# Convolution inputs as 64 own tokens plus a 32-token lead in strips, moved behind the attention; regrouped weight stream and a shorter state chain

**Trace summary.** How to read it: one execution, slowest core, us unless ns; L and a number is a source line. 1 busy time by engine, 2 the same in 40 slices (tenths; PEclk the granted TensorE clock), 3 DMA queues, 4 the chain that set the end, 5 groups by cost and what they waited for, 6 DMA issues and landing times.

```text
span 703.0 us, 6355 instructions; the slowest of 8 cores (698.3 to 703.0 us)
## 1 busy us (share of the span) xinstructions
PE 612.2 (87%) x2696; PEld 231.1 (33%) x2696; DVE 121.4 (17%) x193; ACT 76.3 (11%) x135; POOL 150.1 (21%) x203
## 2 busy tenths in 40 slices
PE   1776999999999999999999999999987868866675
PEld 0222332333243345334444444333324213211121
DVE  3010331001112000000000001400792751000000
ACT  1030200000200170001130211100000001000000
POOL 5205000001392010600111002970464250000000
PEclk9998999999999999999999999999999999899999
DMA  8999999999999999999998789999999999999995
GB/s 262 339 343 344 330 322 346 348 342 340 318 347 340 344 343 324 276 337 345 345 341 272 268 263 312 345 342 346 343 331 333 344 349 344 331 338 347 343 345 202
DMA packets 32236, 229.79 MB, mean 327 GB/s; under 512 B 4016, under 2 KB 4160, under 8 KB 4688
## 3 DMA queue, kind: packets, MB, share of 16 engines
q1 hardware_dynamic: 31104, 226.86, 95.0%
q10 hardware_dynamic: 896, 0.93, 0.7%
q0 software_dynamic: 208, 1.60, 0.7%
HBM read 229.10 MB, written 0.27 MB: 326 GB/s over the span
## 4 chain that ended last, share of the span: by engine, by line
PE 59%; DMA 35%; DVE 4%; POOL 1%; issue 1%; SPq 1%; POOLq 0%
DMA raw<-in_stream 32%; PE acc L574 25%; PE acc L552 22%; DMA raw<-in_w_out 3%; DVE own_w L1221 2%; PE side L683 2%; PE side L646 2%; PE acc L563 2%; PE side L674 1%; PE acc L559 1%; PE side L736 1%; PE acc L759 1%; POOL own_z L1444 0%; POOL own_t L1445 0%; DVE ys L1231 0%
## 5 line engine op out<-in xcount | busy, mean ns | idle before, releaser
L552 PE MATMUL acc<-raw,xs_prm 128*64 128x512 f32 x960 | 231.6, 609 | 30.8 <-DMA raw<-in_stream 24.7
L552 PEld LDWEIGHTS acc<-raw,xs_prm 128*64 128x64 f32 x960 | 60.2, 137 | 170.2 <-issue 118.6
L574 PE MATMUL acc<-raw,x_own 128*128 128x512 f32 x224 | 113.1, 616 | 0.0
L574 PE MATMUL acc<-raw,m_cols 128*128 128x512 f32 x128 | 61.1, 621 | 10.0 <-DMA raw<-in_stream 10.0
L574 PEld LDWEIGHTS acc<-raw,x_own 128*128 128x128 f32 x224 | 39.6, 191 | 57.7 <-issue 57.2
L574 PEld LDWEIGHTS acc<-raw,m_cols 128*128 128x128 f32 x128 | 23.8, 196 | 46.8 <-issue 42.2
L574 PE MATMUL acc<-raw,x_lo 128*128 128x512 f32 x64 | 34.0, 613 | 1.4 <-DMA raw<-in_stream 1.4
L416 POOL TENSOR_SCALAR stat<-stat 128x2 f32<-128x2 f32 (+2 forms) x5 | 1.0, 196 | 143.8 <-DVE stat L1135 106.5
L1342 POOL TENSOR_TENSOR tab<-decay,cosines 128x512 f32<-128x512 f32 x4 | 5.1, 1264 | 93.2 <-PE side L674 65.3
L1221 DVE TENSOR_TENSOR_SCAN own_w<-ssm_par,own_z 128x64 f32<-128x64 f32 x64 | 24.5, 456 | 0.0
L552 PE MATMUL acc<-raw,y_ssm 128*64 128x512 f32 x64 | 15.5, 604 | 9.0 <-DMA raw<-in_stream 9.0
(11 more groups left out here) (275 smaller groups left out, 469.3 us busy)
## 6 DMA issues: line engine op xcount, KB each, us to landing
raw<-in_stream SPq DMA_DIRECT2D x204, 1024.0 KB, 19.5
raw<-in_w_out SPq DMA_DIRECT2D x8, 1024.0 KB, 23.2
mem_rows<-in_mem SPq DMA_DIRECT2D x1, 2048.0 KB, 19.0
x_rest<-in_x_rest_t SPq DMA_DIRECT2D x1, 1536.0 KB, 28.0
bc<-in_ssm_bc POOLq DMA_DIRECT2D x1, 1536.0 KB, 11.9
xs_prm<-in_x_own_t SPq DMA_DIRECT2D x1, 600.0 KB, 6.7
bias<-line_dram ACTq DMA_DIRECT2D x2, 256.0 KB, 7.0
x_res<-in_x_own ACTq DMA_DIRECT2D x1, 256.0 KB, 9.7
```

Of the source, the lines that this page charges most:

```text
L552: last = pe.matmul(acc[half[h], g.banks[0], :], y[:, i, :], w[h], start=first, stop=final and not g.gate)
L574: last = pe.matmul(acc[:, b, :], a, w[k], start=kt == 0, stop=kt == g.kts - 1)
```

**Old kernel.**

- time, median of 3: 715.14 us (712.4 to 715.63)
- the profiled execution: slowest core's span (first to last instruction): 703.0 us (cores 698.3 to 703.0)
- TensorE (PE) busy: 612.2 us, 87%
- VectorE (DVE), ScalarE (ACT), GpSimd (POOL) busy: 121.4, 76.3, 150.1 us
- moved by DMA: 229.79 MB, mean 327 GB/s
- granted TensorE clock, mean over the core: 0.985 of full speed
- the chain that ended last: PE 59%, DMA 35%, DVE 4%

**Computes.**

```python
(s_u, s_z, c_h, c_b, c_c, c_z, a_q, a_k, a_v, a_z, m_q, m_z) = jnp.split(xn @ w_in[l], split_at, axis=-1)
y_ssm = ssm_branch(s_u, lam_re[l], lam_im[l], log_dt[l], b_re[l], b_im[l], c_re[l], c_im[l],
                   d_skip[l], w_glu[l]) * jax.nn.silu(s_z)
y_conv = conv_branch(c_h, c_b, c_c, conv_w[l]) * jax.nn.silu(c_z)
y_att = swa_branch(a_q, a_k, a_v, attn_q_g[l], attn_k_g[l], sinks[l], rel_bias) * jax.nn.silu(a_z)
y_mem = mem_branch(m_q, memn, w_mem_kv[l], mem_q_g[l], mem_k_g[l]) * jax.nn.silu(m_z)
merged = jnp.zeros_like(x)
for bi, yb in enumerate((y_ssm, y_conv, y_att, y_mem)):
    gate = jax.nn.sigmoid(xn @ w_merge[l, bi] + b_merge[l, bi])
    merged = merged + gate * (yb @ w_branch[l, bi])
x = x + merged @ w_out[l]

def conv_branch(h, bg, cg, conv_w):
    v = cg * h
    # causal depthwise convolution over 3 tokens: token n needs v of n-2, n-1 and n
    yc = lax.conv_general_dilated(v, conv_w[:, None, :], window_strides=(1,),
                                  padding=[(CONV_W - 1, 0)], ...)
    return bg * yc
```

**Patch.** The inputs ch and cc of the convolution were products for 128 tokens; they become a product for the 64 own tokens plus one for the last 32 tokens ahead, in four strips of 32 partitions, each for a quarter of the 1024 columns. They leave the mixed part of the stream and stand as own-like units behind the attention's gates; the convolution itself runs behind the gelu. u's wide units come one in six instead of one in five, the attention's keys and values one in three. The memory branch's products with the probabilities are spread over twice as many tiles, and the histories, the attention and the state chain take fewer tiles. The bytes of the stream stay the same.

```diff
-        self.kind = {"u": "two", "km": "two", "akv": "one", "ch": "one", "cc": "one", "vm": "heads"}.get(name, "own")
+        self.kind = {"u": "two", "km": "two", "akv": "one", "ch": "ahead", "cc": "ahead", "vm": "heads"}.get(name, "own")
...
-HEAVY = [(n, j) for n in ("km", "u") for j in range(2)]
-MIDDLE = [("akv", 0), ("ch", 0), ("cc", 0), ("ch", 1), ("cc", 1)]
+HEAVY = [("km", 0), ("km", 1)]
+WIDE = [("u", 0), ("u", 1)]
+MIDDLE = [("akv", 0)]
 LIGHT = [(n, 0) for n in ("mq", "mz", "cb", "cz", "aq", "az", "sz")]
-LIGHT += [(f"gate{MEM}", 0), (f"gate{MEM}", 1), ("vm", 0), (f"gate{CONV}", 0), (f"branch{MEM}", 0), (f"branch{MEM}", 1)]
-LIGHT += [(f"gate{CONV}", 1), (f"gate{ATT}", 0), (f"gate{ATT}", 1), (f"branch{ATT}", 0), (f"branch{ATT}", 1)]
-LIGHT += [(f"branch{CONV}", 0), (f"branch{CONV}", 1), (f"gate{SSM}", 0), ("ga", 0), ("gb", 0), (f"gate{SSM}", 1)]
+LIGHT += [(f"gate{MEM}", 0), (f"gate{MEM}", 1), (f"gate{ATT}", 0), ("vm", 0), (f"gate{ATT}", 1)]
+LIGHT += [(f"branch{MEM}", 0), (f"branch{MEM}", 1), (f"gate{CONV}", 0), (f"gate{CONV}", 1)]
+LIGHT += [("ch", 0), (f"branch{ATT}", 0), (f"branch{ATT}", 1), (f"gate{SSM}", 0), ("cc", 0)]
+LIGHT += [("ga", 0), ("gb", 0), (f"gate{SSM}", 1), (f"branch{CONV}", 0), (f"branch{CONV}", 1)]
...
-MIDDLE_BEAT = "mlmll"
+WIDE_BEAT = "wlllll"
+MIDDLE_BEAT = "mll"
...
 BANKS = 4
 Y_BANK = 1
+A_BANK = 0
+LEAD = 32
+STRIPS = P // LEAD
+SC = W // STRIPS
...
+    beats = "l" * FIRST + HEAVY_BEAT * len(heavy) + WIDE_BEAT * len(wide) + MIDDLE_BEAT * len(middle)
...
-                g.banks = [(2, 3)[turn % 2] if t < mixed else (2, 3, 0)[turn % 3]]
+                g.banks = [(2, 3)[turn % 2] if ahead else (2, 3, 0)[turn % 3]]
                 turn += 1
+                if g.kind == "ahead":
+                    g.banks.append(A_BANK)
+                    ahead -= 1
...
-        conv_t = ry("conv_t", 2, [P, WT, CHUNK])
...
-        v_rows = ry("v_rows", 14, [P, W])
+        v_rows = ry("v_rows", 14, [P, GC])
+        v_lead = ry("v_lead", 16, [P, SC])
...
+        v_cols = r1("v_cols", 0, [P, WT, CONV_PAD + CHUNK])
+        conv_t = r1("conv_t", 4, [P, WT, CHUNK])
...
+        PM_STEPS = range(PM_AT, PM_AT + 2 * WT, 2)
...
-        HIST_AT = [U_TR + 4 + 6 * b for b in range(4)]
+        HIST_AT = [U_TR + 2 + 5 * b for b in range(4)]
         KV_AT = end("akv") + 2
         SW_Q = max(HIST_AT[3] + 6, KV_AT + 6)
         SW_QK = SW_Q + 3
-        SW_P = SW_QK + 8
+        SW_P = SW_QK + 7
         SW_PV = SW_P + 3
-        SW_Y = SW_PV + 4
-        BU_STEPS = 6
-        SCAN_STEPS = 6
-        BU_AT, ROT_AT, SCAN_AT, X_AT, Y_AT = [SW_PV + 3], [], [], [], []
+        SW_Y = SW_PV + 3
+        BU_STEPS = 4
+        SCAN_STEPS = 5
+        BU_AT, ROT_AT, SCAN_AT, X_AT, Y_AT = [SW_PV + 2], [], [], [], []
         for _r in range(2):
             if _r:
-                BU_AT.append(max(ROT_AT[0] + 4, CV_AT + 5))
-            ROT_AT.append(max(BU_AT[_r] + BU_STEPS + 1, Y_AT[0] + 3 if _r else 0))
-            SCAN_AT.append(ROT_AT[_r] + 4)
+                BU_AT.append(ROT_AT[0] + 4)
+            ROT_AT.append(max(BU_AT[_r] + BU_STEPS, Y_AT[0] + 2 if _r else 0))
+            SCAN_AT.append(ROT_AT[_r] + 3)
             X_AT.append(SCAN_AT[_r] + SCAN_STEPS)
-            Y_AT.append(X_AT[_r] + 2 + _r)
-            CV_AT = max(ROT_AT[0] + 4, end("cc", 1) + 4, SW_Y + 3)
-        assert CV_AT + 5 <= Y_AT[0] + 1
+            Y_AT.append(X_AT[_r] + 2)
         GELU_AT = Y_AT[1] + 3
-        assert PM_AT + WT + 3 <= start("vm"), (PM_AT, start("vm"))
-        assert MA_Y + 2 <= start(f"branch{MEM}") and SW_Y + 3 <= start(f"branch{ATT}")
-        assert CV_AT + 6 <= start(f"branch{CONV}")
+        CV_AT = max(GELU_AT + 2, end("cc") + 3)
...
+                elif g.kind == "ahead":
+                    q = (g.name == "cc") * SC
+                    for part in (("own", "lead") if i % 2 == 0 else ("lead", "own")):
+                        if part == "own":
+                            for h in range(HALVES):
+                                last = pe.matmul(acc[half[h], g.banks[0], :], xs[:, i, :], w[h], start=first, stop=final)
+                        else:
+                            for s in range(STRIPS):
+                                c = s % 2 * SC
+                                last = pe.matmul(acc[s * LEAD:(s + 1) * LEAD, A_BANK, q:q + SC],
+                                                 x_own[:, i, CHUNK - LEAD:CHUNK], w[s // 2][:, c:c + SC],
+                                                 start=first, stop=final)
...
                 if t == CV_AT:
-                    pe.wait_ge(*evacuated("cc", 1))
+                    pe.wait_ge(*evacuated("cc"))
                     pe.wait_ge(*cv_dve.after("bz"))
-                    pe.wait_ge(*ss_dve.after("rot0"))
-                    pe.wait_ge(*sw_act.after("cols"))
-                    for f in range(WT):
-                        pe.transpose(side_flat[:, f * P:(f + 1) * P], v_rows[:, f * P:(f + 1) * P], ident)
-                    cv_pe.inc(rows_to_columns(cb[:, :], acc[:, Y_BANK]), "tr")
+                    pe.wait_ge(*ss_dve.after("rot1"))
+                    pe.wait_ge(*ge_dve.after("ys1"))
+                    rows_to_columns(v_rows[:, :], side[:, 0])
+                    for k in range(2):
+                        last = pe.transpose(side[:, 1, k * P:(k + 1) * P], v_lead[:, k * P:(k + 1) * P], ident)
+                    cv_pe.inc(last, "v")
+                    cv_pe.inc(rows_to_columns(cb[:, :], acc[:, Y_BANK]), "cb")
...
+                if t == CV_AT + 1:
+                    act.wait_ge(*cv_pe.after("v"))
+                    act.wait_ge(*co_pool.after("c"))
+                    lead = side[:, 1, 0:2 * P].rearrange("p (k s n) -> p k s n", k=2, n=LEAD)[:, :, :, LEAD - CONV_PAD:]
+                    cv_act.inc(act.activation(v_cols[:, :, 0:CONV_PAD].rearrange("p (s k) n -> p k s n", k=2), lead,
+                                              ACT.Copy), "v")
+                    cv_act.inc(act.activation(two_halves(v_cols[:, :, CONV_PAD:]), halves_of(side[:, 0, :]), ACT.Copy),
+                               "v")
...
                     if g.name == "cc":
-                        dve.wait_ge(*evacuated("ch", g.j))
-                        ins = dve.tensor_tensor(v_rows[:, s], a, v_rows[:, s], ALU.mult)
+                        dve.wait_ge(*evacuated("ch"))
+                        dve.tensor_tensor(v_rows[:, :], a, v_rows[:, :], ALU.mult)
+                        ins = dve.tensor_tensor(v_lead[:, :], acc[:, A_BANK, SC:2 * SC], v_lead[:, :], ALU.mult)
```

More of the change, by code:

```diff
@@ L35 @@
 HIST = L // CHUNK - 1
+CONV_PAD = 2
 REST = HIST * CHUNK
@@ L118, in plan @@
     parts = lambda names: [(g, i) for g in (Group(*n) for n in names) for i in range(g.units)]
-    heavy, middle, light = parts(HEAVY), parts(MIDDLE), parts(LIGHT)
-    beats = "l" * FIRST + HEAVY_BEAT * len(heavy) + MIDDLE_BEAT * (len(middle) // 2)
+    heavy, wide, middle, light = parts(HEAVY), parts(WIDE), parts(MIDDLE), parts(LIGHT)
+    beats = "l" * FIRST + HEAVY_BEAT * len(heavy) + WIDE_BEAT * len(wide) + MIDDLE_BEAT * len(middle)
     beats += "l" * (len(light) - beats.count("l"))
-    stream = [dict(h=heavy, m=middle, l=light)[b].pop(0) for b in beats]
-    mixed = beats.rindex("m")
-    groups, owner, turn = [], {}, 0
+    stream = [dict(h=heavy, w=wide, m=middle, l=light)[b].pop(0) for b in beats]
+    groups, owner, turn, ahead = [], {}, 0, 2
     for t, (g, i) in enumerate(stream):
@@ L381, in hybrid_block @@
         sw_pe = Steps(sem("sw_pe"), [("q", 1), ("k", 1), ("qk", 1), ("p", 1), ("pv", 1), ("y", 1)])
-        cv_act = Steps(sem("cv_act"), [("cols", 1)])
+        cv_act = Steps(sem("cv_act"), [("v", 2), ("cols", 1)])
         cv_dve = Steps(sem("cv_dve"), [("bz", 1), ("acc", 5), ("y", 1)])
-        cv_pe = Steps(sem("cv_pe"), [("tr", 1)])
+        cv_pe = Steps(sem("cv_pe"), [("v", 1), ("cb", 1)])
         sp_pool = Steps(sem("sp_pool"), [("dt", EXP_STEPS), ("lrdt", 1), ("frac", 10), ("den", 3)])
@@ L394, in hybrid_block @@
         hs_dve = Steps(sem("hs_dve"), [("s", 2)])
-        ss_pe = Steps(sem("ss_pe"), [("bu0", 1), ("y0", 1), ("bu1", 1), ("y1", 1)])
+        ss_pe = Steps(sem("ss_pe"), [("bu0", 1), ("bu1", 1), ("y0", 1), ("y1", 1)])
         ss_dve = Steps(sem("ss_dve"), [(f"{w}{r}", n) for r in range(2) for w, n in (("rot", 4), ("scan", 32), ("x", 2))])
@@ L463, in hybrid_block @@
         SW_QK = SW_Q + 3
-        SW_P = SW_QK + 8
+        SW_P = SW_QK + 7
         SW_PV = SW_P + 3
-        SW_Y = SW_PV + 4
-        BU_STEPS = 6
-        SCAN_STEPS = 6
-        BU_AT, ROT_AT, SCAN_AT, X_AT, Y_AT = [SW_PV + 3], [], [], [], []
+        SW_Y = SW_PV + 3
+        BU_STEPS = 4
+        SCAN_STEPS = 5
+        BU_AT, ROT_AT, SCAN_AT, X_AT, Y_AT = [SW_PV + 2], [], [], [], []
         for _r in range(2):
             if _r:
-                BU_AT.append(max(ROT_AT[0] + 4, CV_AT + 5))
-            ROT_AT.append(max(BU_AT[_r] + BU_STEPS + 1, Y_AT[0] + 3 if _r else 0))
```

(53 more changed lines are left out.)

**After the run.** The edit saved 1.5% of the run time.

The kernel after takes 704.88 us (median of 5, beside 715.14 us for before): a ratio of 0.9854 with a 95% interval of 0.9816 to 0.9893. The change makes it faster by 1.5%, about 10.3 us.

What follows compares the result with a forecast made beforehand. The kernel was taken as a race between weight stream (347 GB/s) and TensorE, which frees buffers too late in two stretches. Of about 18 us lost, 12 were expected back, giving 703 us, range 697 to 713.

Steps and rivals of the forecast that it cites:

- The main cause: Before 440 us: the 32 ch and cc units leave, own units in their stead, 30 us less TensorE work.
- The prices: Moved ch and cc units: about 1.45 us of TensorE each, 0.5 of it strips, under the stream's 1.51 us.
- What was lost in all: Stretches where TensorE frees buffers late: about 18 us lost against a stream of 347 GB/s, 12 expected back.
- lag around the histories: Histories come every five tiles and not six, so some lag stays; 12 of the 18 us expected back.
- the first drop: Stream at 276 GB/s for 20 us because busy TensorE frees buffers late; loses 4.1 us against 347 GB/s.
- The way to the other side: State chain squeezed to 14 and 10 tiles: TensorE waits beyond the ring's about 15 us, about 719 us; slower 0.07.

Runs made afterwards that it cites:

- control: The kernel before, unchanged, profiled once on the second chip, where before takes 707.49 us; its profiled execution took 709.35 us.

**Why the prediction was right, and where its reading was off.**

The forecast was 703 us, 12 us faster, because TensorE work leaves the stretches where it holds up the weight stream. The kernel takes 704.88 us, 10.3 us faster (ratio 0.9854, 0.9816 to 0.9893).

**The main cause** is what was forecast: the convolution's input products stood at 350 to 450 us, together with the histories and the tables of the state branch, and there TensorE freed the buffers of the weight stream too late. In the profile before, the stream moved 297 and 307 GB/s in the two halves of this stretch instead of 343; after, it moves 335 and 336 of 336. With nothing changed but half of these products left out of the kernel before, which takes 30 us of TensorE work out of this place, the stretch ran at 336 and 341 of 340 GB/s and the kernel took 698.82 us beside 707.49. That is 8.7 us of the 10 or so, without any move, any cheaper product or any shorter chain.

**The prices.** A new unit, the product for the 64 own tokens with its four strips, was put at about 1.45 us, of which the strips were an estimated 0.5, under the 1.51 us that the stream was to take for a unit. The strips take 0.50 us. A unit takes 1.44 us where units follow each other (2.87 us for two) and 1.51 where side work stands between them, since the own part then takes 1.01 us; the forecast's sum had this switch in no unit. The stream takes 1.56 us at the 336 GB/s of that profile. The Trainium skill says, in TensorE: Matmul & The Clock Gate, Part 3: Packing small matmuls — row/col tiling, that matmuls on different column groups of the array run at the same time. The trace agrees: with the strips issued twice, the 32 records of 256 columns of two units took 1.86 us, 58 ns a record. A record of 512 columns in a product for 128 tokens costs 0.48 us (1.91 us for four), so one of 256 would cost about 240 ns by itself (an estimate), four times as much. For the time this price did not matter within the noise: with the strips issued twice (1.87 to 1.94 us a unit) the kernel was still 10.6 us faster than before (696.94 us beside 707.49). That the units cost less was no part of the gain that can be measured; that they stand where TensorE has room was.

**What was lost in all** was put at about 18 us, by slices of one core against the stream's best slice, 347 GB/s. Over the eight cores of the same profile and against 343 GB/s it is 16.4 us, and 14.7 us in a control on another chip. Of its 18 us the forecast took 12 back and left 6 as lag around the histories of the state branch, which now follow each other more closely; the measured gain is 10.3 us. The share came out about right, but not for this reason. At 350 to 450 us little is lost any more (0.0 and 1.9 us in two profiles of after, 0.6 with the strips issued twice), so most of the lag that was held back did not come. With the strips issued twice the stream regained 12.7 us, and the time fell by only 10.6. So the total was put too high, the lag that stays too high, and what the time keeps of the stream's gain too high as well. That these three partly cancel is luck, and where the difference of 2 us goes is open.

**The step that failed** is the first drop. The forecast put the 276 GB/s at 280 to 300 us in the profile before down to TensorE alone, like the drops to 266 and 252 at 380 to 420 us. The row that it rested on says otherwise: DMA share 0.99. Were late buffers all of it, the engines would be idle, as at 380 to 420 us, with shares of 0.75 and 0.81. In this slice the attention's bias is loaded. The DMA view of the kernel before for 280 to 300 us:

```profile
DMA packets 847, 5.51 MB, mean 276 GB/s; under 512 B 110, under 2 KB 110, under 8 KB 238
...
q1 hardware_dynamic: 687, 4.99, 84.9%
q10 hardware_dynamic: 160, 0.52, 14.2%
...
raw<-in_stream SPq DMA_DIRECT2D x6, 1024.0 KB, 8.4
bias<-line_dram ACTq DMA_DIRECT2D x2, 256.0 KB, 7.0
```

The bias is 0.52 MB, 9% of the bytes, and takes 14.2% of the engines' time, in packets most of which are under 8 KB. The ring was low as well (tiles landed in 8.4 us, against about 20 when the stream leads), so both causes met. A second profile of before, on another chip, shows the latter plainly: there this slice had 261 GB/s at a share of 0.88, so the engines did idle. The change parts them: u at one in six and the memory products over twice the tiles keep the ring fuller, and the bias's load, now at 300 to 320 us, still shows as the one low slice (297 GB/s at a share of 0.97) but with tiles landing in 13.3 us. With u alone back at one in five the slice fell to 271 GB/s, tiles landed in 9.1 us, and the kernel took 698.44 us beside 696.94 for after with its strips issued twice, on the same chip. So this first drop gave some 1.5 us (that difference, which the noise does not confirm) to 3 us (what the stream lost at 250 to 350 us, 4.4 us in before and 1.3 with the strips issued twice) of the gain, not the full 4.1 that it was put at. Over the eight cores, the slice of 20 us with the bias's load lost 3.4 and 3.9 us in the two profiles of before (285 of 343 and 274 of 340 GB/s), and 1.2 us each in two profiles of after and one with the strips issued twice (315 of 336, 323 of 343, 321 of 340), where tiles landed in 12.4 to 15.4 us. By this estimate about two thirds of the first drop were TensorE's and the rest the load's. A kernel without the load was not run. On small packets the Trainium skill, DMA: Bandwidth & Descriptors, Why small descriptors are slow (HBM only), says that each packet carries a fixed overhead. The trace agrees in direction, 14.2% of the time for 9% of the bytes.

**The way to the other side** was a state chain squeezed into fewer tiles, with TensorE waiting for GpSimd's tail for longer than the ring covers, which was put at 15 us. The wait is there and is short. Two of the waits of TensorE between 440 and 580 us in after, and behind them the one for GpSimd in before:

```profile
PE acc L565 <- DMA raw<-in_stream: 17.7, 16, 1.8
...
PE acc L785 <- POOL own_z L1481: 3.4, 1, 3.4
```
```profile
PE acc L759 <- POOL own_z L1446: 4.0, 1, 4.0
```

It waited 3.4 us for GpSimd, 4.0 us before. The chain that ended last shows why the squeeze cost nothing more:

```profile
490.79 5.79 DVE own_w L1256 x5
...
497.57 10.25 DVE own_w L1256 x27
...
507.96 3.32 POOL own_z L1479
511.28 3.30 POOL own_t L1480
...
514.65 2.68 POOL own_z L1481
...
517.37 2.39 PE acc L785 x48
```

From the first scan to the last subtraction are 26.5 us in seven tiles (21 us of stream); the difference is the wait and some lag, and the stream went on at 331 GB/s at 500 to 520 us. The convolution's work on VectorE, which stood between these scans before, is gone from here. Here a wait of a few microseconds with tiles in the ring was free. No run made it longer, so what the ring covers was not measured.

**What to carry to other kernels.**

In a kernel that streams weights at the memory's rate, judge a stretch by three columns together: GB/s, the DMA share and the time from issue to landing. Low GB/s at a low share with early landings (266 GB/s, 0.75, 5.9 us) is an engine that frees buffers late, and work taken out there gives back what the stream lost there and no more: here 30 us of TensorE work gave 8.7 us. Low GB/s at a nearly full share with later landings (297, 0.97, 13.3 us) is most likely the transfers themselves, and moving the engines' work left it here. At a full share with early landings (276, 0.99, 8.4 us) it can be both, and a profile of another execution may tell (261 at 0.88). Where TensorE had room, a dearer product cost nothing that could be measured, so the place of the work is to be settled before its price; and two kernels are to be compared in executions taken side by side, since the stream's own rate differed by 2% between two profiles here.

**What was not expected of the hardware.**

At 200 to 250 us the undisturbed stream moved 336 to 345 GB/s a core in different profiles of this study, and the level did not go with the kernel: 343 and 340 for before, 336 and 343 for after. All four profiles on the second chip had 340; whether the level belongs to the chip or to the execution is open. At 229.8 MB a core, 336 against 343 is 684 against 670 us, more than the change itself. The Trainium skill, DMA: Bandwidth & Descriptors, Specifications, gives about 358 GB/s as the limit of the memory for each core when both cores of a pair stream; no stretch of 50 us here reached it, the highest mean of the eight cores being 346.5.
